# Strassen's scheme for the conv part of the in-projection in a hybrid decoder block on eight cores

## The edit

The 48 weight tiles of c, h and b are reordered so that two tiles hold a pair of channel tiles of one projection, as four quarters of a 2 x 2 block matrix (even and odd input chunks, two output tiles). Tokens are halved too. Each of the 24 groups (q; eight pairs jp, with kinds c, h, b) takes seven products of 16 steps instead of eight: products 1, 6, 7, 5, 2, 3, 4, of 2 x 257 columns for c and h, and of 512 for b. VectorE forms five weight sums for every group, and once five sums of token quarters, two of them in place in XT. Products 7, 3 and 4 are added in PSUM onto an earlier product, after ScalarE (k1c, k5c) or VectorE (ca, cb, cd) has read that; VectorE combines four results per group. Outputs of both mixers go to y_d in DRAM as they come up (the last pair of channel tiles stays in yT), and are read into yT before the out-projection, whose chunks lie in another order.

```diff
-        pst = [es.enter_context(nc.psum_tensor("ps%d" % i, [128, 512], F32)) for i in range(8)]
+        pall = es.enter_context(nc.psum_tensor("ps", [128, 4096], F32))
+        pst = [pall[:, i * 512:(i + 1) * 512] for i in range(8)]
...
+        XTv = XT.rearrange("p (i k) t -> p i k t", k=2)
+        G1, G6, G7 = [view(AB, lo, 16 * HW, BF16).rearrange("p (i t) -> p i t", t=HW) for lo in (0, 32832, 49280)]
+        cws = [view(TT, 21504 + i * 4096, 2048, BF16) for i in range(3)]
+        k22, k1c, k5c, kq, k11 = [view(TT, lo, HW) for lo in (33792, 35848, 47128, 49184, 51240)]
+        inv2 = view(TT, 0, XTW)
+        cS = [view(TT, 4104 + f * 4104, XTW) for f in range(2)]
+        t1 = [view(TT, 12312 + f * 4096, TOK) for f in range(2)]
+        ys = [[view(AB, lo + f * 2048, TOK, BF16) for f in range(2)] for lo in (16448, 28672)]
...
+        def cv_weights(q):
+
+            i = CV0 + 2 * q
+            f0, f1 = slot[i % 4], slot[(i + 1) % 4]
+            return {1: cws[0], 2: cws[1], 5: cws[2], 3: f0[:, 0:2048], 4: f1[:, 2048:4096],
+                    6: f1[:, 0:2048], 7: f0[:, 2048:4096]}
+
+        def cv_x(n, i, lo, hi):
+
+            return {1: G1[:, i, lo:hi], 6: G6[:, i, lo:hi], 7: G7[:, i, lo:hi], 2: XTv[:, i, 0, lo:hi],
+                    4: XTv[:, i, 1, lo:hi], 3: XTv[:, i, 0, 512 + lo:512 + hi],
+                    5: XTv[:, i, 1, 512 + lo:512 + hi]}[n]
+
+        def y_at(half, cc):
+
+            if half:
+                return yT[:, cc if cc < 8 else 8 + cc, :]
+            return yT[:, 24 + cc if cc < 8 else cc, :]
+
+
+        CB = {"C": 0, "E": 2, "A": 4, "B": 6}
+        wide = lambda s: pall[:, CB[s] * 512:CB[s] * 512 + 1024].rearrange("p (b c) -> p b c", c=512)[:, :, 0:257]
+        two = lambda v: v.rearrange("p (b c) -> p b c", c=257)
...
+            for hd in range(16):
+                for h in range(2):
+                    e.wait_ge(*act_in.at("yb", hd, h))
+                    e.dma_start(out=y_d[hd][:, h * 512:(h + 1) * 512], in_=yb[h]).then_inc(*yb_st[h].on(hd))
+                if hd + 2 < 16:
+                    bias_load(hd + 2)
+            for jp in range(7):
+                for f in range(2):
+                    e.wait_ge(*act_in.at("ya", jp, f))
+                    if jp > 0:
+                        e.wait_ge(*ya_st[f].at(jp - 1))
+                    e.dma_start(out=y_d[16 + 2 * jp + f], in_=ys[jp % 2][f]).then_inc(*ya_st[f].on(jp))
+
+            def y_load(n, c, p, k):
+                e.dma_start(out=yT[:, p:p + k, :], in_=y_d[c:c + k].rearrange("c p t -> p c t")).then_inc(*y_in[n].on(0))
+
+            for f in range(2):
+                e.wait_ge(*ya_st[f].at(6))
+            e.wait_ge(*pe_in.at("m", 23, 1))
+            y_load(0, 0, 0, 8)
+            y_load(3, 24, 8, 6)
+            e.wait_ge(*pe_in.at("m", 23, 6))
+            y_load(1, 8, 16, 8)
+            e.wait_ge(*pe_in.at("m", 23, 7))
+            y_load(2, 16, 24, 8)
...
+            def cv_mul(q, n, s, first, last):
+
+                w = cv_weights(q)[n]
+                b = CB[s]
+                for k in range(16):
+                    l = w[:, k * 128:(k + 1) * 128]
+                    more = not first
+                    if q % 3 == 2:
+                        m = e.matmul(pst[b][:, 0:512], lhsT=l, rhs=cv_x(n, k, 2, HW), start=first and k == 0,
+                                     stop=last and k == 15, skip_group_check=more)
+                        continue
+                    for z in range(2):
+                        m = e.matmul(pst[b + z][:, 0:257], lhsT=l, rhs=cv_x(n, k, z * 257, z * 257 + 257),
+                                     start=first and k == 0, stop=last and k == 15, skip_group_check=more)
+                m.then_inc(*pe_in.on("m", q, n))
+
+            def late_spatial(hd, b):
+
+                e0 = (hd % 4) * 128
+                for h in range(2):
+                    if hd == 12:
+                        e.wait_ge(*act_in.at("gv", 3, h * 4 + 3))
+                    elif hd == 14:
+                        e.wait_ge(*dve_in.at("tb", 12, h))
+                    elif hd == 15:
+                        e.wait_ge(*dve_in.at("tb", 13, h))
+                    banks.now[("sp", hd, h)] = b + h
+                    for c in range(4):
+                        m = mul(pst[b + h], c * 128, 128, [(gv[:, h * 4 + c, e0:e0 + 128], wm3[:, hd, :])])
+                    m.then_inc(*pe_in.on("sp", hd, h))
+
+            for sig_, event in banks.drained:
+                e.wait_ge(*sig_.at(*event))
+            for q in range(24):
+                if q == 0:
+                    for r in range(4):
+                        e.wait_ge(*dve_in.at("gs", 1, r))
+                e.wait_ge(*dve_in.at("cw", q, 1))
+                if q > 0:
+                    e.wait_ge(*dve_in.at("cd", q - 1))
+                cv_mul(q, 1, "C", True, True)
+                if q == 0:
+                    late_spatial(12, 4)
+                    late_spatial(13, 6)
+                e.wait_ge(*dve_in.at("cw", q, 6))
+                if q > 0:
+                    e.wait_ge(*dve_in.at("ca", q - 1))
+                else:
+                    e.wait_ge(*dve_in.at("gs", 6, 3))
+                cv_mul(q, 6, "E", True, True)
+                if q == 0:
+                    late_spatial(14, 4)
+                    late_spatial(15, 6)
+                e.wait_ge(*dve_in.at("cw", q, 7))
+                if q == 0:
+                    e.wait_ge(*dve_in.at("gs", 7, 3))
+                e.wait_ge(*act_in.at("k1", q))
+                cv_mul(q, 7, "C", False, True)
+                e.wait_ge(*dve_in.at("cw", q, 5))
+                if q == 0:
+                    e.wait_ge(*dve_in.at("tb", 14, 1))
+                    e.wait_ge(*dve_in.at("gs", 4, 3))
+                else:
+                    e.wait_ge(*dve_in.at("oA", q - 1))
+                    if q == 1:
+                        e.wait_ge(*dve_in.at("sqb", 15, 1))
+                        for t in range(NT):
+                            m = mul(pst[4], t, 1, [(sqacc[:, t * 128:(t + 1) * 128], ones_f[:, 0:1])])
+                        m.then_inc(*pe_in.on("ssb"))
+                        e.wait_ge(*act_in.at("invb"))
+                cv_mul(q, 5, "A", True, True)
+                e.wait_ge(*dve_in.at("cw", q, 2))
+                e.wait_ge(*(dve_in.at("tb", 15, 1) if q == 0 else dve_in.at("oB", q - 1)))
+                cv_mul(q, 2, "B", True, True)
+                if q == 0:
+                    e.wait_ge(*dve_in.at("gs", 3, 3))
+                e.wait_ge(*act_in.at("k5", q))
+                cv_mul(q, 3, "A", False, True)
+                pe_in.also("tile", CV0 + 2 * q)
+                e.wait_ge(*dve_in.at("cb", q))
+                cv_mul(q, 4, "B", False, True)
+                pe_in.also("tile", CV0 + 2 * q + 1)
+            i = OUT0
+            banks.n = 0
+            banks.drained = [(dve_in, ("cd", 23)), None, (dve_in, ("ca", 23)), None, (dve_in, ("oA", 23)), None,
+                             (dve_in, ("oB", 23)), None]
...
-            e.wait_ge(*dve_in.at("xh"))
-            for j in range(16):
-                e.wait_ge(*slot_in[i % 4].at(i))
-                for p in range(3):
-                    piece(("c", j, p), i, p * 342, 342, dve_in, "c", j, p)
-                    if j == 0:
-                        if p == 2:
-                            pe_in.also("tile", i)
-                        spatial(12 + p)
-                if j > 0:
-                    pe_in.also("tile", i)
-                i += 1
-                e.wait_ge(*slot_in[i % 4].at(i))
-                for p in range(3):
-                    piece(("h", j, p), i, p * 342, 342, dve_in, "h", j, p)
-                    if j == 0 and p == 0:
-                        spatial(15)
-                pe_in.also("tile", i)
-                i += 1
-                e.wait_ge(*slot_in[i % 4].at(i))
-                for p in range(2):
-                    piece(("b", j, p), i, 2 + p * 512, 512, dve_in, "y", j, p)
-                pe_in.also("tile", i)
-                i += 1
-                if j == 0:
-                    e.wait_ge(*dve_in.at("sqb", 15, 1))
-                    sums_by_token("ssb", act_in, "invb").then_inc(*pe_in.on("ssb"))
...
-                        e.wait_ge(*(act_in.at("yb", 15, 1) if half else act_in.at("ya", 15)))
+                        for n in ((0, 1) if half else (2, 3)):
+                            e.wait_ge(*y_in[n].at(0))
+                        if half == 0:
+                            e.wait_ge(*act_in.at("ya", 7, 1))
...
+            def channel_out(jp):
+
+                for f in range(2):
+                    e.wait_ge(*dve_in.at("y", jp, f))
+                    if jp > 1:
+                        e.wait_ge(*ya_st[f].at(jp - 2))
+                    j = 2 * jp + f
+                    e.activation(out=ys[jp % 2][f], in_=t1[f], func=AF.Copy, scale=ga[:, j:j + 1]
+                                 ).then_inc(*act_in.on("ya", jp, f))
```

(258 more changed lines are left out.)

15 lines of the change are left out of this document (5 added, 10 removed).

## The program it belongs to

```python
def short_conv_mixer(b_gate, c_gate, h_in, conv_w):
    h = c_gate * h_in
    hp = jnp.pad(h, ((0, 0), (CONV_K - 1, 0), (0, 0)))   # causal
    y = conv_w[0] * hp[:, 0:S]
    for k in range(1, CONV_K):
        y = y + conv_w[k] * hp[:, k:k + S]
    return b_gate * y

xn = rmsnorm(h, mix_norm_g[l])                           # D_MODEL = 4096
proj = jnp.einsum('bsd,de->bse', xn, w_in[l])
b_gate, c_gate, h_in, u, v = jnp.split(proj, ...)        # 2048 channels each
y_a = short_conv_mixer(b_gate, c_gate, h_in, conv_w[l])
y_b = chunked_spatial_gating(gelu(u), gelu(v), spatial_w[l], spatial_b[l])   # 16 heads of 128
y = concatenate([rmsnorm(y_a, ...), rmsnorm(y_b, ...)], axis=-1)
h = h + jnp.einsum('bse,ed->bsd', y, w_out[l])
xn = rmsnorm(h, mlp_norm_g[l])
a = square(relu(xn @ w_up[l]))                           # D_FF = 16384
h = h + a @ w_down[l]
out = rmsnorm(h, final_norm_g)
```

## The kernel as it stood

| | us |
|---|---|
| time, median of 3 (lowest 4736.92) | 4738.16 |
| the profiled execution's own time | 4742.52 |
| its span, slowest core | 4740.9 |
| spans of the eight cores | 4725.6 to 4740.9 |
| PE busy | 4690.8 (99%) |
| DVE busy | 2434.0 (51%) |
| ACT busy | 684.8 (14%) |

### One profiled run, no edit

One profiled execution on the slowest core, in us unless ns is written; L12 is line 12 of the kernel. 1 busy time (PEld: TensorE's weight loads), 2 busy tenths in 40 slices (PEclk: granted clock), 3 DMA queues, 4 the chain that ended last, 5 costly groups with the idle time before them and its releaser, 6 DMA issues.

```text
span 4740.9 us, 60007 instructions; the slowest of 8 cores (4725.6 to 4740.9 us)
## 1 busy us (share of the span) xinstructions
PE 4690.8 (99%) x22818; PEld 2223.3 (47%) x22818; DVE 2434.0 (51%) x3262; ACT 684.8 (14%) x1156; POOL 284.4 (6%) x472
## 2 busy tenths in 40 slices
PE   9999999999999999999999999999999999999998
PEld 4444655555444444444444444444444444444443
DVE  6311322222333544444444444447777777878876
ACT  5211100000111122222222222210000000000004
POOL 1000000000000000000000000000000000000013
PEclk9999999999999999999999999999999999999999
DMA  9544444445889767667676766677777788998988
GB/s 228 92 81 76 74 79 74 79 74 111 170 173 170 157 121 136 122 123 134 125 133 124 134 129 128 128 158 150 169 164 159 176 181 193 216 204 214 216 194 275
DMA packets 267144, 692.65 MB, mean 146 GB/s; under 512 B 48624, under 2 KB 160240, under 8 KB 222320
## 3 DMA queue, kind: packets, MB, share of 16 engines
q0 software_dynamic: 62256, 399.01, 48.4%
q1 hardware_dynamic: 184800, 246.71, 17.3%
q10 hardware_dynamic: 19808, 43.09, 3.1%
HBM read 958.23 MB, written 111.67 MB: 226 GB/s over the span
## 4 chain that ended last, share of the span: by engine, by line
PE 94%; DMA 3%; DVE 1%; issue 1%; ACT 0%; SPq 0%; ACTq 0%; DVEq 0%
PE ps L583 94%; DMA TT<-h_d 2%; DVE AB L1087 1%; DMA ws<-w_kq 0%; DMA hh_d<-TT 0%; DVE TT L1087 0%; DVE TT L1172 0%; SPq L297 0%; DVE TT L1090 0%; ACT TT L850 0%; SPq L301 0%; ACT AB L977 0%; DVE ws L1087 0%; DVE TT L1150 0%; ACT ws L1052 0%
## 5 line engine op out<-in xcount | busy, mean ns | idle before, releaser
L583 PE MATMUL ps<-AB,ws 128*128 128x512 bf16 (+1 forms) x7968 | 1529.0, 351 | 7.2 <-DVE AB L1104 2.7
L583 PE MATMUL ps<-AB,TT 128*128 128x512 bf16 x6096 | 1346.0, 379 | 4.8 <-DVE AB L1087 4.8
L1087 DVE TENSOR_TENSOR AB<-ps,AB 128x512 f32<-128x512 f32 x1385 | 923.2, 686 | 762.5 <-PE ps L583 760.2
L583 PEld LDWEIGHTS ps<-AB,ws 128*128 128x128 bf16 x7968 | 773.0, 97 | 735.8 <-issue 13.1
L583 PEld LDWEIGHTS ps<-AB,TT 128*128 128x128 bf16 x6096 | 596.9, 98 | 725.5 <-issue 7.5
L583 PE MATMUL ps<-ws,AB 128*128 128x512 bf16 x4272 | 927.9, 379 | 6.0 <-DVE ws L1112 3.9
L583 PEld LDWEIGHTS ps<-ws,AB 128*128 128x128 bf16 x4272 | 417.2, 98 | 511.4 <-issue 9.8
L583 PE MATMUL ps<-AB 128*128 128x512 bf16 x1840 | 406.7, 379 | 8.4 <-DVE AB L1087 8.4
L1087 DVE TENSOR_TENSOR TT<-ps,TT 128x342 f32<-128x342 f32 (+1 forms) x192 | 115.5, 603 | 470.8 <-PE ps L583 470.7
L1087 DVE TENSOR_TENSOR TT<-TT 128x512 f32<-128x512 f32 (+4 forms) x258 | 263.3, 1033 | 76.6 <-ACT TT L850 69.1
L583 PEld LDWEIGHTS ps<-AB 128*128 128x128 bf16 x1840 | 179.5, 98 | 227.1 <-issue 11.6
(11 more groups left out here) (115 smaller groups left out, 1822.6 us busy)
## 6 DMA issues: line engine op xcount, KB each, us to landing
ws<-w_up POOLq DMA_DIRECT2D x88, 1024.0 KB, 11.7
AB<-w_d POOLq DMA_DIRECT2D x80, 768.0 KB, 12.7
a_d<-AB SPq DMA_DIRECT2D x118, 448.0 KB, 5.2
ws<-w_cv POOLq DMA_DIRECT2D x48, 1024.0 KB, 8.9
TT<-w_up POOLq DMA_DIRECT2D x40, 1024.0 KB, 11.3
ws<-w_out POOLq DMA_DIRECT2D x32, 1024.0 KB, 15.2
TT<-w_d POOLq DMA_DIRECT2D x40, 768.0 KB, 18.8
ws<-w_d POOLq DMA_DIRECT2D x40, 768.0 KB, 24.1
```

The source lines that it names most:

```text
L583: m = e.matmul(bank[:, lo:lo + n], lhsT=l, rhs=r, start=first and i == 0, stop=last and i == len(pairs) - 1, skip_group_check=more)
L1087: return e.tensor_tensor(out=o, in0=a, in1=b, op=op)
```

## A guess before measuring

TensorE was taken to bound the conv projections, busy without a gap at full granted clock. 77 us saved - 20 (first pair) - 10 (later pairs) - 4 (small costs) = 43 us gained, so 4695 us, range 4672 to 4728 us.

## Timing with the edit

Run time stayed within half a per cent, down by 0.37%.

| | before | after |
|---|---|---|
| time, us | 4736.92 to 4743.03 | 4718.68 to 4722.03 |
| ratio to before (95% interval) | | 0.9963 (0.9948 to 0.9978) |
| the profiled execution's own time | 4742.52 | 4721.16 |
| its span, slowest core | 4740.9 | 4719.6 |
| spans of the eight cores | 4725.6 to 4740.9, mean 4732.6 | 4701.9 to 4719.6, mean 4712.6 |

The changed kernel is 0.37% faster, about 18 us; 43 us had been predicted.

The account below looks back on a forecast made before the run.

Parts of the forecast that it names:

- the reads of the mixers' outputs ahead of the out-projection: Before the out-projection: 2 MB each take 7 to 20 us while six products run; within about 4 us for three small costs.
- two small waits: In the conv stage: ScalarE's square root and the draining of all banks at the start; about 4 us together with the reads.
- Matmuls removed: Conv projections: seven products instead of eight per pair of channel tiles, 677 us before, 599 after; gains about 77 us.
- The first group: First pair: VectorE finishes heads 12 to 15 and eight quarter sums before products 5, 2, 3, 4; some 20 us wait.
- Later c groups: First group of later pairs: product 4 awaits a vector sum behind square additions and scalar activations; seven times, about 10 us.
- The square root: Second group: product 5 awaits ScalarE's square root; part of about 4 us shared with bank draining and the reads.
- the start of the stage: Conv stage start: all banks are drained first; part of about 4 us shared with the square root and the reads.
- The strongest way to a slower time: Conv stage: 257-column matmuls no faster than 342-column ones (148 ns) add 125 us, near 4820 us; no separate chance given.

## Afterwards

### Why the prediction was wrong, and where it was right

Predicted were 43 us (4695 us); measured were about 18 (4719 to 4722 us, ratio 0.9963). The direction and the gain's source were right, the size was not.

**Main cause: the reads of the mixers' outputs ahead of the out-projection.** The changed kernel sends these outputs (y) through DRAM and reads them back before the out-projection. The prediction put 4 us on the reads together with two small waits, arguing that 2 MB take 7 to 20 us and are hidden under the six products that still run. Measured were 18.0 to 23.1 us of idle TensorE on the eight cores, and none with three of the four reads left out, at 4703 to 4707 us. The step that failed is that overlap: it sets the time of one read against the six products. Those run for 20.7 us (1084.2 to 1104.9 us), and 2 MB reads of x in the kernel before did take 10.7 to 22.0 us each; the prediction shows no row for its own 7 to 20. But four reads stand in one queue here, 5.5 MB up to the last part that the first half of the out-projection needs, and those took 42 us, to 1126. Nor were the weight tiles on the other queue counted, two at the start of these 42 us and two from 1106 us on. Beside a weight tile the read queue moved 0.11 to 0.15 MB in 4 us, alone 1.47 MB: the two queues had as many packets through (67 and 66 in 4 us), and a weight packet lands 8 KB, one of y 2 KB. With the later two weight tiles held back until the reads were in, the idle time was 5.2 to 10.0 us with the same bytes read; with that and the reads in the order of need, 0.8 to 4.9 us. The wait also lowered the clock: the 48 matmuls behind it took 12.0 to 13.5 us on the eight cores, and 10.5 on all of them where the three reads were left out.

**Matmuls removed: right mechanism, oversized by some 6 us.** The prediction had 677 us before and 599 after, 77 saved. At the spacing that the timeline shows, the products take 16 x (192 x 145.3 ns + 64 x 216 ns) = 667.5 us before (the whole stage 670.6) and 596.0 after, so 71 saved. The rate of the 257-column matmul was right (113 ns predicted, 112 measured). The rate of the 342-column one was taken as 148 ns, busy time over count, where 32 in a row took 145 ns (4.65 us from the first start to the start of what follows). The busy time of such a row is 4.81 us, as it runs to the end of its last matmul, which the next one overlaps; the 384 matmuls counted end in such a tail six times, which makes 56.7 us of 384 x 145.3 ns = 55.8. No record of them is missing.

**The first group: 20 us of wait predicted, 14.0 measured.** Some 5 us more were lost because the matmuls between the waits ran at a lower clock, which the prediction had not named; that the two make 19 is luck. Where VectorE made its eight quarter sums in time that it had stood idle, the stage was 5.7 us shorter in the mean, so its chain sets this length.

**Later c groups: 10 us predicted, 6.8 measured** (seven waits, each about 1 us), through the chain as predicted: ScalarE's activations, then the two square additions, then the sum that product 4 awaits.

**The rest of the sum.** The square root cost 1.7 us of wait and 1.6 of low clock, the start of the stage, where TensorE awaits the draining of all banks, 1.9 us (the trace names no releaser for it); that is 5 us, where 4 had been put on these two and the reads together. The strongest way to a slower time, 257-column matmuls bound by weight loads, did not occur. The measured terms make 71 - 19 - 7 - 3 - 2 - 20 (the reads) - 2 (the clock behind them) = 18 us.

**What the sum could not hold.** It took every microsecond saved ahead of the out-projection as one at the end. With the three reads left out, 20 us of idle time less lowered the mean of the cores' spans by 13 us and the time by 15; measured each against the kernel before timed beside it, the time by nearly 20. With new order and held tiles, 17 us less of it gave 5 to 7 us of another wait (x for the residual comes late, behind y in the same queue) and no gain in time that stands clear of the noise (ratio 0.9961, and 0.9963 for the changed kernel). TensorE's waits behind 3400 us, in the down-projection, are 3 to 25 us per core and change from kernel to kernel, and within the kernel before from core to core (7.6 to 17.9 us). VectorE waits for reads of h_d there, 46 to 59 us in all on the slowest core of every kernel, the one before included (56.6). That TensorE's waits grow because of what was saved earlier was not shown. Shown is that the slowest core's end does not follow the mean of the cores: mean spans of 4702 to 4708 us (4709 to 4713 in the changed kernel) went with a slowest core of 4717.5 to 4719.9 (4717.1 to 4720.5). What decides which core meets these waits stays open.

### What to carry to other kernels

Before you move an operand through DRAM at a stage boundary, list every transfer of that window on all queues, with sizes, packet sizes and the order of need. Add up what stands in one queue. A duration read elsewhere holds only with the same company: here small packets beside large ones got a share by packet count, not by bytes. Issue reads in the order in which they are needed, and behind them request weights that are needed only later. Then look for the next wait in the same queue, and judge by the slowest core, not by the stage that became shorter: here both mends took 17 us off one wait and nothing clear of the noise off the time.

### What was new about the hardware

- While two DMA queues of a core had work, as many packets of each went through: 67 and 66, 74 and 74 in 4 us, with 0.55 and 0.14 MB, 0.60 and 0.15 MB. Alone, the queue of 2 KB packets moved 1.47 MB in 4 us.
- After 5.5 us without a matmul TensorE restarted at a granted clock of 0.50, which is the lower of its two levels, 1.2 GHz; the row is that of the changed kernel, 500 to 505 us (its last three numbers are granted clock, DMA share and GB/s). The 64 matmuls of 257 columns that began there took 10.1 us, where such a row at full clock takes 7.3. Four rows of the stage ran in part at that clock, and cost some 7 us more than at full clock.

```profile
500.00:505.00 5.00, 4.71 (x23) 3.32 (x24) 2.75 (x6) 2.08 (x4) 0.00 (x0) 0.50 0.15 52
```
